# Sums for the next norm gathered while a branch's tiles arrive, and triangular inverses as two 64-wide halves

### Which function is being tuned?

```python
# second stack, one layer (ctx goes the same way with its own modulation)
hx = modulate(rmsnorm(x, g_pre_mix[l]), mx[0], mx[1])
...
x = x + mx[2] * rmsnorm(out_x, g_post_mix[l])
hx = modulate(rmsnorm(x, g_pre_mlp[l]), mx[3], mx[4])
x = x + mx[5] * rmsnorm(sq_relu_mlp(hx, w_mlp1[l], w_mlp2[l]), g_post_mlp[l])
...
# first stack, RWKV-7: per token and head
s_kk = jnp.einsum('bhvk,bhk->bhv', S, kk_t)
S = (S * w_t[:, :, None, :] - s_kk[..., None] * (kk_t * a_t)[:, :, None, :]
     + v_t[..., None] * k_t[:, :, None, :])
y = jnp.einsum('bhvk,bhk->bhv', S, r_t)
```

### What does the change do?

Two parts. First, with y the branch's output, g its gain and r its 1/rms, the sum of squares of the new x is taken as sum(x^2) + 2 r sum(x g y) + r^2 sum((g y)^2). While the branch's last eight units are copied out, VectorE and ScalarE form x g y and (g y)^2 per tile and add them up (`added`); after the last one TensorE sums these over the channels (`added_sums`), and `total` combines them. The sum of squares itself is kept from norm to norm (`XS`). The post-norm of a tile is then done in the opening, just ahead of that tile's norm, and the context's post-norm in the context's norm. Second, an inverse is done as two diagonal 64x64 halves of each head, stored side by side and doubled in five levels (eight matmuls of 64x64 where there were four of 128x128, the transposes as plain matmuls by a 64-wide identity, one filler matmul for two), and a last step that makes the off-diagonal 64x64 block with four 64x64 matmuls each. In `run_state` the matmuls of the new state and the output go by pairs of heads.

```diff
...
-            L, Tm, Z = (rw_inv[c % 2][:, j] for j in range(3))
-            Q = rw_Q[c // 2][:, c % 2]
+            L, Tm, Z, Q, low = (rw_inv[c % 2][:, j] for j in range(5))
             b0, b1 = 2 * (c % 2), 2 * (c % 2) + 1
...
+            def each(b, lhs, rhs, halves=(0, 64)):
+                for h in range(MH):
+                    for s in halves:
+                        m = pe.matmul(bank[b][s:s + 64, h * HD:(h + 1) * HD], lhs[s:s + 64, h, :], rhs[s:s + 64, h, :],
+                                      start=True, stop=True)
+                return m
...
                 if lv > 1:
-                    keep_busy(b1, 2)
+                    keep_busy(b1, 1)
                 pe.wait_ge(DVE.sem, DVE.at("inv_q", l, c, lv - 1))
-                for h in range(MH):
-                    x = pe.matmul(bank[b0][:, h * P:(h + 1) * P], L[:, h, :], Q[:, h, :], start=True, stop=True)
+                last = lv == RW_LEVELS - 1
+                if last:
+                    for h in range(MH):
+                        x = pe.matmul(bank[b0][0:64, h * HD:(h + 1) * HD], low[64:P, h, :], Q[64:P, h, :],
+                                      start=True, stop=True)
+                else:
+                    x = each(b0, L, Q)
                 x.then_inc(PE.sem, PE.tick("inv_z", l, c, lv))
                 for h in range(MH):
-                    x = pe.transpose(bank[b1][:, h * P:(h + 1) * P], Q[:, h, :], ident)
+                    for s in (0,) if last else (0, 64):
+                        x = pe.matmul(bank[b1][s:s + 64, h * HD:(h + 1) * HD], Q[s:s + 64, h, :],
+                                      k_("ident64")[s:s + 64, :], start=True, stop=True)
                 x.then_inc(PE.sem, PE.tick("inv_t", l, c, lv))
                 yield
                 pe.wait_ge(DVE.sem, DVE.at("inv_z", l, c, lv))
                 pe.wait_ge(ACT.sem, ACT.at("inv_t", l, c, lv))
-                for h in range(MH):
-                    x = pe.matmul(bank[b0][:, h * P:(h + 1) * P], Tm[:, h, :], Z[:, h, :], start=True, stop=True)
-                x.then_inc(PE.sem, PE.tick("inv_q", l, c, lv))
+                each(b0, Tm, Z, (0,) if last else (0, 64)).then_inc(PE.sem, PE.tick("inv_q", l, c, lv))
                 yield
...
+            heads = ((0, 1), (2, 3))
+            for hh in heads if c < 3 else ():
+                for h in hh:
+                    pe.matmul(to_x(h), nat(1, h), nat(2, h), start=True, stop=False)
+                if hh == heads[0]:
+                    pe.wait_ge(DVE.sem, DVE.at("rw_u", l, c))
+                for h in hh:
+                    m = pe.matmul(to_x(h), nat(0, h), rw_U[:, 64 * h:64 * h + 64], start=False, stop=True)
...
-                for h in range(MH):
...
+            for hh in heads:
+                for h in hh if c else ():
                     pr = 64 * (h % 2)
-                    o = bank[4 + h % 2][pr:pr + 64, 64 * (h // 2):64 * (h // 2) + 64]
...
-                    if h == 0:
...
-                m.then_inc(PE.sem, PE.tick("rw_x", l, c))
-            for h in range(MH):
-                pr = 64 * (h % 2)
...
-                if c:
...
-                pe.matmul(o, nat(2, h), M[:, 2, h, :], start=c == 0, stop=False)
...
+                    pe.matmul(to_y(h), rw_X[pr:pr + 64, h // 2, :], hs(r_, h, c), start=True, stop=False)
+                for h in hh:
+                    pe.matmul(to_y(h), nat(2, h), M[:, 2, h, :], start=c == 0, stop=False)
+                if hh == heads[0]:
                     pe.wait_ge(DVE.sem, DVE.at("rw_u", l, c))
-                m = pe.matmul(o, rw_U[:, 64 * h:64 * h + 64], M[:, 1, h, :], start=False, stop=True)
+                for h in hh:
+                    m = pe.matmul(to_y(h), rw_U[:, 64 * h:64 * h + 64], M[:, 1, h, :], start=False, stop=True)
...
-        def post_sums(tag, us, ctx):
+        def added_sums(tag, us, ctx, following):
...
                 pe.wait_ge(DVE.sem, DVE.at("evict", us[-SLOTS]))
+            keep_busy(7, 6)
+            pe.wait_ge(DVE.sem, DVE.at("evict", us[-2]))
             for j, (t0, nt) in enumerate(parts2(ctx)):
-                sum_squares(tag, j, nt, 4 + j, (0 if j else 8, 16 if j == ctx else 0))
+                sum_a, part_a, sum_b, part_b = ADDED[tag[0]][j]
+                third = bank[following[3] % SLOTS]
+                to_a, to_b = (third[:, 0:TC], third[:, TC:2 * TC]) if j else (bank[6][:], bank[7][:])
+                pe.wait_ge(DVE.sem, DVE.at("ss", tag, j, KD - 2))
+                pe.matmul(bank[4 + j][:, 0:nt], ones[:], SS[j], start=True, stop=False)
+                pe.wait_ge(ACT.sem, ACT.at("sq", tag, j, KD - 1))
+                pe.matmul(bank[4 + j][:, 0:nt], ones[:], SQ[j], start=False, stop=True).then_inc(
+                    PE.sem, PE.tick("sumsq", tag, j))
+                pe.wait_ge(DVE.sem, DVE.at("aa", tag, j, KD - 2))
+                pe.wait_ge(DVE.sem, DVE.at("evict", us[-1]))
+                pe.matmul(to_a, ones[:], sum_a[:], start=True, stop=False)
+                pe.wait_ge(ACT.sem, ACT.at("aq", tag, j, KD - 1))
+                pe.matmul(to_a, ones[:], part_a[:], start=False, stop=True).then_inc(PE.sem, PE.tick("sum_a", tag, j))
+                pe.wait_ge(DVE.sem, DVE.at("bt", tag, j))
+                pe.matmul(to_b, ones[:], sum_b[:], start=True, stop=False)
+                pe.matmul(to_b, ones[:], part_b[:], start=False, stop=True).then_inc(PE.sem, PE.tick("sum_b", tag, j))
+            keep_busy(following[2] % SLOTS, 10 if ctx else 18)
...
-            act.wait_ge(PE.sem, PE.at("sumsq", tag, j))
-            rstd(buf[2], bank[b][:, 0:nt], D, eps_col, "rstd", tag, j)
+            if post:
+                act.wait_ge(DVE.sem, DVE.at("total", post, j))
+                rstd(buf[2], XS[j][:], D, eps_col, "rstd", tag, j)
+            else:
+                act.wait_ge(PE.sem, PE.at("sumsq", tag, j))
+                rstd(buf[2], bank[b][:, 0:nt], D, eps_col, "rstd", tag, j)
...
+            for j, (t0, nt) in enumerate(parts2(ctx)):
+                if n == 0:
+                    act.wait_ge(DVE.sem, DVE.at("gains", tag))
+                elif n > 1:
+                    act.wait_ge(DVE.sem, DVE.at("aa", tag, j, n - 1))
+                act.activation(ADDED[tag[0]][j][1 if n else 0][:], OUT[:, n, t0:t0 + nt], ACTF.Square,
+                               scale=small[:, 16 + 8 * j + n:17 + 8 * j + n]).then_inc(ACT.sem, ACT.tick("aq", tag, j, n))
...
             made = 0
+            if stream:
+                stream(0)
...
+                    if stream and made:
+                        stream(made)
...
+                w, last = 1 << lv, lv == RW_LEVELS - 1
+                yield
...
+                if last:
+                    v.tensor_scalar(Z[0:64], hb64(b0)[0:64], -1.0, None, ALU.mult).then_inc(
+                        DVE.sem, DVE.tick("inv_z", l, c, lv))
+                else:
+                    mask = k_("levels")[:, (lv - 1) * 32:lv * 32].unsqueeze(1).broadcast_to([P, MH, 32])
+                    v.wait_ge(DVE.sem, DVE.at("inv_clear", l, c, lv - 1))
+                    v.tensor_tensor(half(Z, w, 1), half(hb64(b0), w, 1), blocks(mask, w), ALU.mult).then_inc(
+                        DVE.sem, DVE.tick("inv_z", l, c, lv))
...
-                v.tensor_tensor(half(Q, w, 1), half(Q, w, 1), half(hb(b0), w, 1), ALU.add).then_inc(
-                    DVE.sem, DVE.tick(*(("inverses", l, c) if last else ("inv_q", l, c, lv))))
-                if not last:
+                if last:
+                    v.tensor_copy(full[0:64, :, 64:P], hb64(b0)[0:64]).then_inc(DVE.sem, DVE.tick("inverses", l, c))
+                else:
+                    v.tensor_tensor(half(Q, w, 1), half(Q, w, 1), half(hb64(b0), w, 1), ALU.add).then_inc(
+                        DVE.sem, DVE.tick("inv_q", l, c, lv))
...
+        def added(tag, n, ctx):
+            for j, (t0, nt) in enumerate(parts2(ctx)):
+                _, _, sum_b, part_b = ADDED[tag[0]][j]
+                v.wait_ge(DVE.sem, DVE.n)
+                v.scalar_tensor_tensor(part_b[:] if n else sum_b[:], OUT[:, n, t0:t0 + nt],
+                                       small[:, 16 + 8 * j + n:17 + 8 * j + n], XC[:, n, t0:t0 + nt], ALU.mult,
+                                       ALU.mult).then_inc(DVE.sem, DVE.tick(*(("bt", tag, j) if n == KD - 1 else ())))
+                if 0 < n < KD - 1:
+                    v.wait_ge(DVE.sem, DVE.n)
+                    v.tensor_tensor(sum_b[:], sum_b[:], part_b[:], ALU.add).then_inc(DVE.sem, DVE.tick())
+            for j in range(2 if ctx else 1):
+                if n < KD - 1:
+                    add_square(tag, j, n)
+            for j in range(2 if ctx else 1):
+                sum_a, part_a, _, _ = ADDED[tag[0]][j]
+                if 0 < n < KD - 1:
+                    v.wait_ge(ACT.sem, ACT.at("aq", tag, j, n))
+                    v.tensor_tensor(sum_a[:], sum_a[:], part_a[:], ALU.add).then_inc(DVE.sem, DVE.tick("aa", tag, j, n))
+        def total(post, j, following):
```

(172 more changed lines are left out.)

39 lines of the change are left out of this document (12 added, 27 removed).

### What did one profiled run look like?

The page is one execution under the profiler, slowest core; times in us unless marked ns, Lnnn a source line. Parts: engine busy times, 40 slices in busy tenths (PEclk is TensorE's granted clock), DMA queues, the critical chain, the costliest instruction groups (busy, mean ns, idle before and its releaser), DMA issues.

```text
span 4031.6 us, 46750 instructions
## 1 busy us (share of the span) xinstructions
PE 3784.3 (94%) x19092; PEld 3125.3 (78%) x19092; DVE 2331.3 (58%) x3901; ACT 1346.3 (33%) x2182; POOL 86.2 (2%) x124
## 2 busy tenths in 40 slices
PE   4999988999999999989999999988999999999998
PEld 3888777778878887777788787677888877677886
DVE  5656565487766565664876567546333356665434
ACT  3322443232242224432322432535112234354222
POOL 0000000000000000000000000000000000000000
PEclk8999998899999999999999999999999999999999
DMA  6665220256646652202555222011222212212332
GB/s 228 193 198 167 83 57 1 68 157 198 194 143 199 193 175 87 63 1 63 177 175 165 68 69 79 1 42 42 63 63 63 63 42 74 73 32 69 95 98 84
DMA packets 570837, 414.23 MB, mean 103 GB/s; under 512 B 10848, under 2 KB 535392, under 8 KB 569856
## 3 DMA queue, kind: packets, MB, share of 16 engines
q1 hardware_dynamic: 531680, 269.52, 23.1%
q0 software_dynamic: 32640, 125.84, 9.2%
q10 hardware_dynamic: 6304, 15.89, 1.1%
HBM read 407.95 MB, written 2.10 MB: 102 GB/s over the span
## 4 chain that ended last, share of the span: by engine, by line
PE 84%; DVE 9%; ACT 4%; DMA 2%; issue 1%; DVEq 0%; ACTq 0%
PE bank L469 25%; PE bank L471 24%; PE bank L470 24%; PE bank L919 1%; DVE WL L1616 1%; PE bank L642 1%; PE bank L831 1%; PE bank L633 1%; DVE OUT L2060 1%; PE bank L889 1%; DVE XC L2062 1%; DVE CA L2104 1%; PE bank L502 1%; DVE ada_dump L1634 1%; DVE WT L2249 1%
## 5 line engine op out<-in xcount | busy, mean ns | idle before, releaser
L469 PE MATMUL bank<-H1H,WH 128*128 128x512 f32 x1856 | 740.5, 399 | 59.0 <-DVE WL L1616 28.9
L1616 DVE TENSOR_TENSOR WL<-stage,WH 128x1024 fp32r<-128x1024 f32 (+1 forms) x518 | 623.2, 1204 | 246.0 <-ACT WH L1012 244.8
L471 PE MATMUL bank<-H1H,WL 128*128 128x512 f32 x1856 | 728.8, 393 | 0.0
L470 PE MATMUL bank<-H1L,WH 128*128 128x512 f32 x1856 | 728.6, 393 | 0.0
L1012 ACT CAST WH<-stage 128x1024 fp32r<-128x1024 f32 (+1 forms) x518 | 534.5, 1033 | 556.3 <-DMA stage<-in_w_mlp 250.4
L469 PE MATMUL bank<-HH,WH 128*128 128x512 f32 (+1 forms) x1584 | 563.0, 355 | 33.4 <-DVE HL L1685 16.0
L470 PE MATMUL bank<-HL,WH 128*128 128x512 f32 (+1 forms) x1584 | 559.0, 353 | 0.0
L471 PE MATMUL bank<-HH,WL 128*128 128x512 f32 (+1 forms) x1584 | 558.5, 353 | 0.0
L470 PE MATMUL bank<-GL,WH 128*128 128x512 f32 (+1 forms) x1472 | 545.9, 371 | 0.0
L469 PE MATMUL bank<-GH,WH 128*128 128x512 f32 (+1 forms) x1472 | 545.7, 371 | 0.0
L471 PE MATMUL bank<-GH,WL 128*128 128x512 f32 (+1 forms) x1472 | 545.5, 371 | 0.0
(11 more groups left out here) (374 smaller groups left out, 3766.1 us busy)
## 6 DMA issues: line engine op xcount, KB each, us to landing
ada_w<-in_w_ada POOLq DMA_DIRECT2D x120, 1024.0 KB, 5.5
stage<-in_w_ffn_in SPq DMA_DIRECT2D x176, 512.0 KB, 3.8
stage<-in_w_mlp SPq DMA_DIRECT2D x128, 512.0 KB, 3.8
stage<-in_w_ffn_out SPq DMA_DIRECT2D x64, 512.0 KB, 4.2
stage<-in_w_in SPq DMA_DIRECT2D x46, 512.0 KB, 3.6
stage<-in_w_mix_in SPq DMA_DIRECT2D x40, 512.0 KB, 3.6
stage<-in_w_ffn_out SPq DMA_DIRECT2D x32, 384.0 KB, 3.3
stage<-in_w_mix_out SPq DMA_DIRECT2D x16, 512.0 KB, 4.1
```

The source lines that it names most:

```text
L469: pe.matmul(out, WH[:, s, k, :], hi[:, k, t0:t0 + nt], start=first and k == ks[0], stop=False)
L470: pe.matmul(out, WH[:, s, k, :], lo[:, k, t0:t0 + nt], start=False, stop=False)
L471: m = pe.matmul(out, WL[:, s, k, :], hi[:, k, t0:t0 + nt], start=False, stop=last and k == ks[-1])
L1616: v.tensor_tensor(WL[:, s, 0:kt], stage[:, s, 0:kt], WH[:, s, 0:kt].bitcast(F32), ALU.subtract).then_inc(DVE.sem, DVE.tick("w_lo", u))
```

### What were the times without the change?

| | |
|---|---|
| time, median of 3 | 4043.19 us (4031.84 to 4050.91) |
| the profiled execution's own time, and its span | 4032.89 us, 4031.6 us |
| busy: TensorE, its weight loads, VectorE, ScalarE | 94%, 78%, 58%, 33% |
| mean granted TensorE clock | 0.974 of full |
| longest chain, by engine | TensorE 84%, VectorE 9%, ScalarE 4% |
| inverses and attention, two layers | about 561 to 676 us and 1670 to 1796 us |
| last tile of a branch copied out, to first matmul of the next | 2713.59 to 2742.53, 3283.53 to 3312.45, 3635.72 to about 3662 us |
| matmuls of 512 columns in an opening, start to start | about 0.23 us |

### Did it help?

The kernel now needs 1.3% less time.

The changed kernel takes 3993.01 us (median, 3987.45 to 3995.88) beside 4041.91 us of the kernel before: ratio 0.9874, 95% interval 0.9855 to 0.9894, 49 us less. The profiled execution took 3987.45 us with a span of 3986.2 us, 45.4 us under the span before.

What follows compares the result with a forecast made beforehand. TensorE was taken to set the end wherever weights stream, but to do nothing useful at the three handovers. Handovers 25, inverses 18 and state 4 sum to 47 us off 4043: 3996 us, between 3966 and 4018.

Steps and rivals of the forecast that it cites:

- the new handovers from one branch to the next: Three handovers between branches: shorter waits for VectorE, less what the opening gives back, save 25 us in all.
- the half-wide inverses: Inverse stages of both layers: smaller matmuls save 8 to 10 us per layer, 18 in all.
- the order of the state's matmuls by pairs of heads: State stage: taking the heads in pairs saves 4 us.
- The first matmul of the next branch: Handover: about 13 us from the last tile's copy until the first matmul.
- 8, 8 and 9: Savings in us counted for the three handovers after about half of the 16 us is given back; 25 in all.
- VectorE's four operations a tile: Opening: 2.9 us a tile against TensorE's 2.7 us step, two weight splits between; about half of 16 us given back.
- Eight 64x64 matmuls: Inverses: halves of the array overlap, so eight such matmuls should take about 0.5 us.
- the transposes, forecast to cost what they did: Inverses: plain transposes were claimed to cost the same as before.
- a level of two chunks: Inverses: TensorE's time for it falls from 5.4 us to about 3.5.
- The feared way to the other side: Inverses and after: small matmuls and less filler halve the clock, adding 100 us, about 4095 us; slower given 0.03.

### Why was the prediction right, and which terms were not?

The forecast of 3996 us (47 us off) met 3993 us, but that the sum fits so well is luck: two of its terms came out too large and one far too small. No one part is the main cause; three parts of similar size make up the 49 us. Put alone into the kernel before, the new handovers from one branch to the next gave 18.7 us (95% interval 11.7 to 25.5; forecast 25), the half-wide inverses 12.1 (6.9 to 17.4; forecast 18) and the order of the state's matmuls by pairs of heads 21.0 (12.9 to 29.9; forecast 4). Their sum is 51.8 us and together they gave 48.9, so they act independently within the scatter. The term that the forecast had most wrong is the order of the state's matmuls.

**Pairs of heads: 4 us forecast, taken from no row; 16.5 to 21 measured.** The change put alone into the kernel before gave 4021.2 us against 4042.2; taken out of the changed kernel it cost 16.5 us. Over five profiles with the old order the state took 59.8 to 72.4 us a layer, mean 67.0; over three with the new one 57.9 to 62.0, mean 59.1. That is 7.8 us a layer, 15.7 for two. An output block (the result of one chunk of 128 tokens) has per head a matmul of 64 rows and two of 128 rows by 64 columns. Head by head these advanced 0.95 us per head at the full clock, by pairs 0.95 us per two heads; at the half clock it was 1.66 and 1.67 us. So heads whose outputs lie in different halves of the array run side by side when like follows like. With three chunks that have all three matmuls, this is 3 x 2 x 0.95 = 5.7 us a layer at the full clock and 10.0 at the half clock; the old state ran at both (mean clock 0.67 to 0.87).

What the old order lost, it lost to the 64-row matmul between the others. The first chunk has none, its output matmuls are all of one shape, and there the orders are equally fast. Timeline of TensorE at the half clock, the kernel before and then the changed one; each line holds two matmuls in two passes each:

```profile
691.52 0.69 PE L718 MATMUL bank<-rw_M,rw_nat 128*64 128x128 f32 x4
691.95 0.69 PE L721 MATMUL bank<-rw_M,rw_U 128*64 128x128 f32 x4
```

```profile
690.54 0.64 PE L752 MATMUL bank<-rw_M,rw_nat 128*64 128x128 f32 x4
690.97 0.64 PE L756 MATMUL bank<-rw_M,rw_U 128*64 128x128 f32 x4
```

Both advance 0.43 us per two matmuls. The Trainium skill, "TensorE: Matmul & The Clock Gate", Part 3 (packing small matmuls), says that matmuls at different tile positions of the array run concurrently; the trace agrees, with two heads in the time of one. The Trainium skill, "TensorEngine Tiling (Array Packing)", Key Properties, adds: "Changing tiling mode (not just tile) drains the TensorE". The old order changes the shape twice with every head, the new one twice with every pair. How much is lost overlap and how much the changes of shape themselves take, no run separates. An estimate from the first chunk: two matmuls of one shape would advance 0.21 us at the full clock (half of 0.43), three such lines 0.64 of the 0.95 us, so about two thirds of the saving would be overlap and one third changes of shape.

**Handovers: the wait was halved as forecast, but more of it was given back.** The first matmul of the next branch comes 14.9 us after the last copy, instead of 28.9; the forecast said 13. Up to the first low part (a normalised tile is split into a high and a low part for the matmuls) 14.1, 14.1 and 12.1 us were won, and 4.4, 6.8 and 6.2 us of that were left when the next stage had got going; the forecast had kept 8, 8 and 9. It had put the loss down to VectorE's four operations a tile, 2.9 us against the 2.7 of a TensorE step, with two weight splits in between. The four operations do take 2.91 us, but for the tiles 4 to 8 the trace shows no wait of TensorE. It waits for the second and the third tile, 1.06 and 3.40 us in the first handover, 1.66 and 1.76 in the second, 1.06 and nothing in the third, which has no context. Before each of these tiles VectorE has a weight split of 1.2 us, which the kernel before did ahead of the opening (the stretch in which the next branch's first units take the tiles one by one). Before the third it has, beside that, the four operations of the context's sum of squares, 1.8 us, which the forecast had not counted there. After the eighth tile TensorE waits for the context. Timeline of TensorE, changed kernel, first handover:

```profile
2706.69 0.50 PE L481 MATMUL bank<-HH,WH 128*128 128x512 f32 x1 [1.06 <-DVE HL L1745]
...
2712.44 0.69 PE L481 MATMUL bank<-HH,WH 128*128 128x512 f32 x1 [3.40 <-DVE HL L1745]
...
2736.49 0.58 PE L481 MATMUL bank<-HH,WH 128*128 128x256 f32 x1 [1.22 <-DVE HL L1745]
```

The context's low parts come every 1.84 us instead of every 1.0. In the first handover TensorE waits for five of them, 4.0 us in all, and its granted clock falls to half. Two stretches of the changed kernel's timeline, 256 columns each, show the price:

```profile
2742.17 0.41 PE L481 MATMUL bank<-HH,WH 128*128 128x256 f32 x1
2742.39 0.41 PE L482 MATMUL bank<-HL,WH 128*128 128x256 f32 x1
...
2747.40 0.28 PE L481 MATMUL bank<-HH,WH 128*128 128x256 f32 x1
2747.52 0.28 PE L482 MATMUL bank<-HL,WH 128*128 128x256 f32 x1
```

The same matmuls start 0.21 us apart at 1.2 GHz, behind a stretch of waits, and 0.12 us apart at 2.4 GHz. With the post-norm of all but the first tiles left out the kernel took 3959.2 us, 33.9 us less, and TensorE's busy share of the opening rose from 17.7 of 22.3 us to 19.4 of 20.7. So VectorE's work there is what holds the opening. The 33.9 us are not what the move cost: the three handovers gave back about 23 us, and this kernel leaves out work that the kernel before did as well.

**Inverses: the matmuls shrank as forecast, the level and the stage less.** Eight 64x64 matmuls advance 0.51 us (forecast 0.5). But the transposes, forecast to cost what they did, take 0.57 us instead of 0.43, and the one filler 0.42, nearly what two took before (0.45): a level of two chunks fell from 5.4 to about 4.1 us of TensorE, where the forecast had 3.5. TensorE's work in the stage falls from 98.3 to 86.3 us in layer 0 and from 101.2 to 84.9 in layer 1. But the stages shrank by 2.9 and 7.2 us in the trace, from 119.6 to 116.1 us on average over three profiles with the old inverses and four with the new, and the kernel by 12.1 us with this part alone, against 18. Two things are seen. First, the start: VectorE builds a pair of chunks with 26 operations instead of 12, because the kernel gives each half of 64 partitions its own instruction; before the attention's first scores it needs 8.6 us instead of 5.1, twice a layer. Second, TensorE waits meanwhile and loses its clock. The windows view of the same ten microseconds (granted clock in the third column from the right), of the kernel before and then of the changed one:

```profile
568.00:578.00 10.00, 7.81 (x64) 7.08 (x64) 3.62 (x13) 4.59 (x15) 0.00 (x0) 1.00 0.01 2
```

```profile
568.00:578.00 10.00, 7.57 (x74) 5.16 (x74) 6.67 (x22) 4.65 (x14) 0.00 (x0) 0.50 0.01 2
```

The rest of the shortfall fits the softmax of the attention, which shares the stage and was not touched (ScalarE is busy for 49 us before and 47 after); this was not tried by a run. Dropping one filler of two by itself moved nothing (4040.1 against 4042.7 us).

**The feared way to the other side** was that small matmuls let the clock fall through the inverses, for 100 us. It fell, from 0.99 to 0.88 and from 0.96 to 0.90 of full in the two stages, but mostly around the starts, and there was less work to slow down.

### What carries over to other kernels?

Before moving work out of a serial wait into a stream, price it tile by tile in the order in which the engine meets it. Here 14 us less wait left 4 to 7 us: in front of the second and third tile VectorE also had weight splits and the context's sums, and the second stream queued behind the first. The steady tiles, 2.9 us of VectorE against 2.7 of TensorE, cost no wait that the trace shows. Small matmuls that use halves of the array are worth ordering so that like shapes on opposite halves stand next to each other: that reordering, with no work removed, gave as much as the algebraic change. Where all shapes were alike, it gave nothing. A smaller matmul in a chain that VectorE and ScalarE share is worth only what TensorE alone was holding up.

### What did the hardware show that was not expected?

- A filler of 128x128 between 64x64 matmuls advances TensorE's timeline by 0.42 us; two fillers between 128x128 matmuls advanced it by 0.45 us in the kernel before. By these two numbers the changes of shape cost about as much as a filler.
- With equal work and order, the state of a layer took 59.8 us at a mean granted clock of 0.87 and 72.4 us at 0.67. Where in this chain of short dependent matmuls the clock stands at half differs from layer to layer and from kernel to kernel.
- VectorE operations on 64 partitions by 128 elements took 0.29 us, those on 128 by 128 0.28 us and those on 128 by 256 0.42 us: an operation on half the partitions took as long as one on all of them.
